# Gates projected feature by token, and the decode softmax by chunk maxima, in a hybrid attention step

### What does this kernel compute?

```python
h = rms_norm(x, norm_w)
q_n, kv_c, kv_s, kv_w, g_n, z_n, q_d, k_d, v_d, z_d = split_proj(h @ w_in)   # 1024 -> 3864 columns
# native sparse attention: 8 query heads of 64, 2 KV heads, three branches
kc, vc = compressed_kv(kv_c)        # one row for each 16 tokens
o_cmp, o_sel = nsa_cmp_sel(...)     # over compressed rows; over the 16 best blocks of 64
o_win = window_attend(...)          # over the last 512 tokens
# differential attention: 8 heads, two softmaxes of 32 dimensions each
p = masked_softmax(q_d @ k_d.T, kpos <= qpos)
a = p[:, :, 0] - lam * p[:, :, 1]
o_d = rms_norm(a @ v_d, diff_out_norm) * (1 - lam_init)
# gates and output
o_n = sum(o_branches * sigmoid(g_n))
y = x + concat([o_n * silu(z_n), o_d * silu(z_d)]) @ w_out
```

### What was edited?

- The inverse root mean squares of the prompt's rows are spread over partitions by four matmuls behind tile 5, and VectorE scales the prompt's transposed input by them, so that tiles from 6 on need no scale when they are kept.
- The gate tiles (20 to 27) are computed feature by token: weights stationary, input moving. The eight turns of the gates are gone.
- The decode scores stay in PSUM: VectorE takes the maximum of each chunk of 512, ScalarE exponentiates the chunk from PSUM to SBUF with that maximum, and factors for each chunk are folded into the weights that turn the probabilities. The last K step moves from behind tile 27 to behind tile 28.
- The compressed scores of the prompt go to banks 0 and 1, as 16 matmuls with a block-diagonal key tile instead of 32.
- The order at the end: the new tokens' gates are computed before the softmax is closed; the window values and the first two V steps come before tile 31.
- Three stores of GpSimd's queue change places.

```diff
-        TURNS = [..., "qn0", "qn1", "qn2", "qn3", "ks", "kw", "z0", "z1", "z2", "z3", "z4", "z5", "z6", "z7"]
+        TURNS = [..., "qn0", "qn1", "qn2", "qn3", "ks", "kw"]
-        K_LATE = (2, 2, 2, 2, 3, 3, 3, 2, 3, 3, 3, 2)
+        K_LATE = (2, 2, 2, 2, 3, 2, 2, 2, 3, 3, 3, 2, 2)
+        Z_TILES = range(20, 28)
+        X_NORMED = 6
+        def tile_home(n):
+            c, t = n // TILES, n % TILES
+            if n in Z_TILES:
+                return z_t(n - Z_TILES[0])
+            return proj[:, t, c * CHUNK:c * CHUNK + width(c)]
...
# TensorE: a tile
                 pe.wait_ge(s("proj_kept"), n - 1)
+                if n == X_NORMED:
+                    pe.wait_ge(s("x_normed"), 1)
                 for k in range(KC):
-                    last = mm(banks[:, 3 + n % 2, 0:width(c)], xt[:, k, P * t:P * t + P], w_ring[:, c % 2, k, 0:width(c)],
-                              start=k == 0, stop=k == KC - 1)
+                    if n in Z_TILES:
+                        of, by = w_ring[:, c % 2, k, P * t:P * t + P], xt[:, k, 0:SEQ]
+                    else:
+                        of, by = xt[:, k, P * t:P * t + P], w_ring[:, c % 2, k, 0:width(c)]
+                    last = mm(banks[:, 3 + n % 2, 0:width(c)], of, by, start=k == 0, stop=k == KC - 1)
...
             tile(5)
             second_layer(1)
+            for t in range(TILES):
+                last = mm(banks[:, 7, P * t:P * t + P], x_rs[:, t:t + 1].broadcast_to([P, P]), ident, start=True, stop=True)
+            last.then_inc(s("rs_spread"), 1)
...
# TensorE: behind tile 16 + i
                 if i == 12:
-                    pe.wait_ge(s("scores_kept"), 8)
+                    pe.wait_ge(s("turned_kept"), N_TURNS)
                     for t in range(TILES):
                         for r in range(GRP):
-                            for g in range(2):
-                                last = mm(banks[:, 6 + g, 32 * (4 * t + r):32 * (4 * t + r) + 32],
-                                          proj[64 * g:64 * g + 64, t, C_QN + P * r:C_QN + P * r + P], p_kc_t[64 * g:64 * g + 64, :],
-                                          start=True, stop=True, tile_position=(64 * g, 0))
+                            at = 64 * (GRP * (t % 2) + r)
+                            last = mm(banks[:, t // 2, at:at + 64], proj[:, t, C_QN + P * r:C_QN + P * r + P], p_kc_t,
+                                      start=True, stop=True)
                 if i == 13:
-                    pe.wait_ge(s("z_done"), TILES)
-                    for k in range(4):
-                        turn_blocks(f"z{k}")
-                if i == 14:
                     pe.wait_ge(s("win_vector"), step("win_probs"))
...
+                if i == 14:
                     pe.wait_ge(s("c_probs"), 1)
...
-                    pe.wait_ge(s("z_done"), 2 * TILES)
-                    turn_blocks("z4")
-                    turn_blocks("z5")
                     pe.wait_ge(s("diff_weights"), 1)
-                    pe.wait_ge(s("c_turned_kept"), 2)
...
-                if i == 15:
                     pe.wait_ge(s("new_proj_used"), 8)
-                    mm(banks[0:DEC, 5, 0:DH], own_rows, own_weights, start=True, stop=True).then_inc(s("own_weighted"), 1)
-                    turn_blocks("z6")
-                    turn_blocks("z7")
+                    mm(banks[0:DEC, 5, 0:DH], own_rows, const("hmap"), start=True, stop=True).then_inc(s("own_weighted"), 1)
+                    pe.wait_ge(s("probs_kept"), 3)
+                    pe.wait_ge(s("win_vector"), step("win_probs_kept"))
+                    pe.wait_ge(s("win_new_in"), 16 * DEC)
...
+                    last.then_inc(s("win_tensor"), 1)
+                    pe.wait_ge(s("probs_kept"), 4)
+                    for v in range(V_EARLY):
+                        v_step(v)
...
# ScalarE
-                last = A(proj[:, t, c * CHUNK:c * CHUNK + width(c)], of, ACT.Copy, scale=x_rs[:, t:t + 1])
+                last = A(to, of, ACT.Copy, scale=x_rs[:, t:t + 1] if n < X_NORMED else 1.0)
...
+            def chunk_exps(i):
+                act.wait_ge(s("chunk_maxed"), i + 1)
+                if i == 4:
+                    act.wait_ge(s("pre_ready"), DEC)
+                A(wide[:, CHUNK * i:CHUNK * i + CHUNK], banks[:, 6 + i % 2, :], ACT.Exp, bias=k_max[:, i:i + 1],
+                  accum_out=k_sums[:, i:i + 1]).then_inc(s("scores_kept"), 1)
...
-                    act.wait_ge(s("diff_max"), 1)
-                    A(scores, scores, ACT.Exp, bias=work[:, 144:145], accum_out=work[:, 145:146]).then_inc(s("diff_exps"), 1)
+                    chunk_exps(7)
+                    act.wait_ge(s("k_maxed"), 1)
+                    A(k_factors, k_max, ACT.Exp, bias=k_top, scale=-1.0).then_inc(s("k_factored"), 1)
...
# VectorE
-            def keep_scores(i):
+            def chunk_max(i):
                 dve.wait_ge(s("k_used"), 8 * i + 8)
-                if i == 4:
-                    dve.wait_ge(s("pre_ready"), DEC)
-                V.tensor_copy(wide[:, CHUNK * i:CHUNK * i + CHUNK], banks[:, 6 + i % 2, :]).then_inc(s("scores_kept"), 1)
+                V.tensor_reduce(k_max[:, i:i + 1], banks[:, 6 + i % 2, :], AX.X, ALU.max, negate=True).then_inc(s("chunk_maxed"), 1)
...
             sum_new(1)
+            dve.wait_ge(s("rs_spread"), 1)
+            dve.wait_ge(s("proj_ready"), X_NORMED)
+            x_prompt = xt[:, :, 0:SEQ]
+            V.tensor_tensor(x_prompt, x_prompt, bc(banks[:, 7, :], KC, 1), ALU.mult).then_inc(s("x_normed"), 1)
             a_hidden(2)
...
-            V.tensor_reduce(work[:, 144:145], scores, AX.X, ALU.max, negate=True).then_inc(s("diff_max"), 1)
```

More of the change, by code:

```diff
@@ L207, in program @@
         ring = sb("ring", [P, 16384])
-        wide = sb("wide", [P, 4104])
+        wide = sb("wide", [P, PAST])
         xt = sb("xt", [P, KC, SEQ + DEC])
@@ L218, in const @@
             return consts[:, at:at + n]
-        d_weights, own_rows, own_weights = work[:, 0:64], work[:, 64:72], work[:, 72:80]
+        own_rows = work[:, 64:72]
         lam_work = work[:, 80:144]
+        k_max, k_sums, k_factors = work[:, 80:89], work[:, 89:98], work[:, 98:107]
+        k_parts, k_top, k_total = work[:, 107:116], work[:, 116:117], work[:, 117:118]
         ident = const("ident")
@@ L240, in program @@
         kc_tmp = proj[:, :, C_VD:COLS]
-        scores = wide[:, 0:PAST + 1]
+        scores = wide[:, :]
         def kc_t(b):
@@ L258, in program @@
         pos_sum = xn[:, 2048:2176].rearrange("p (k e) -> p k e", k=2)
-        p_kc_t, block_row = picked[:, 0:32], small[:, 4:15]
+        p_kc_t, block_row = picked[:, 0:64], small[:, 4:15]
         p_hid = picked[:, 32:96].rearrange("p (k n) -> p k n", k=2)
@@ L743, in _, with v_step @@
                     k_step(n)
+            def v_step(v):
+                b, st = v // 8, v % 8
+                pe.wait_ge(s(f"page_in{st % 4}"), 64 * (K_STEPS // 4 + 2 * b + st // 4 + 1))
+                if st == 0 and b > 0:
+                    pe.wait_ge(s("v_added"), b)
+                for i in range(4):
+                    last = mm(banks[32 * i:32 * i + 32, 7, :], probs_t[:, 4 * st + i, 32 * (b // 4):32 * (b // 4) + 32],
+                              k_ring[:, st % 4, i, :], start=st == 0, stop=st == 7, tile_position=(0, 32 * i))
+                last.then_inc(s("v_used"), 1)
             for i in range(16):
@@ L878, in _ @@
                     last.then_inc(s("win_tensor"), 1)
+                if i == 14:
                     pe.wait_ge(s("c_probs"), 1)
-                    for g in range(2):
+                    for m in range(2):
                         for t in range(TILES):
-                            last = tr(banks[:, 6 + g, P * t:P * t + P], c_exp[:, g, t, :], ident)
+                            last = tr(banks[:, m, P * t:P * t + P], c_exp[:, t, P * m:P * m + P], ident)
                     last.then_inc(s("c_turned"), 1)
-                    pe.wait_ge(s("z_done"), 2 * TILES)
-                    turn_blocks("z4")
-                    turn_blocks("z5")
                     pe.wait_ge(s("diff_weights"), 1)
-                    pe.wait_ge(s("c_turned_kept"), 2)
                     for g in range(PAGES):
@@ L891, in _ @@
                             pe.wait_ge(s("probs_kept"), g // 8 - 1)
-                        last = mm(banks[:, 6 + (g // 8) % 2, 64 * (g % 8):64 * (g % 8) + 64], scores[:, P * g:P * g + P], d_weights,
-                                  start=True, stop=True)
+                        last = mm(banks[:, 6 + (g // 8) % 2, 64 * (g % 8):64 * (g % 8) + 64], scores[:, P * g:P * g + P],
+                                  d_weights[:, g // 8, (g // 4) % 2, :], start=True, stop=True)
                         if g % 8 == 7:
@@ L913, in _ @@
[L913 to L922, removed]
@@ L923, in _ @@
-            last.then_inc(s("win_tensor"), 1)
+                    mm(banks[0:DEC, 5, 0:DH], own_rows, const("hmap"), start=True, stop=True).then_inc(s("own_weighted"), 1)
```

(161 more changed lines are left out.)

61 lines of the change are left out of this document (16 added, 45 removed).

### What does the profiler show before the change?

The page is one execution under the profiler, slowest core; times in us unless marked ns, Lnnn a source line. Parts: engine busy times, 40 slices in busy tenths (PEclk is TensorE's granted clock), DMA queues, the critical chain, the costliest instruction groups (busy, mean ns, idle before and its releaser), DMA issues.

```text
span 787.6 us, 14765 instructions
## 1 busy us (share of the span) xinstructions
PE 730.9 (93%) x4789; PEld 353.5 (45%) x4789; DVE 442.5 (56%) x953; ACT 206.2 (26%) x522; POOL 82.1 (10%) x155
## 2 busy tenths in 40 slices
PE   6999999999999999998999996898897887999997
PEld 2465645354544456443545461344443352433542
DVE  5351350915704357998463828958769656644373
ACT  3011012002010213122233233635456334333200
POOL 0000000000000000020002016500646200000000
PEclk9999999999999999999999997999999976999999
DMA  8897987999898989989797129998999839974621
GB/s 306 232 308 214 345 271 265 321 351 358 296 362 277 378 322 352 374 275 395 254 305 257 37 75 304 330 318 292 267 327 316 291 138 387 367 270 134 265 111 55
DMA packets 134007, 218.59 MB, mean 278 GB/s; under 512 B 17617, under 2 KB 58746, under 8 KB 132714
## 3 DMA queue, kind: packets, MB, share of 16 engines
q1 hardware_dynamic: 113210, 192.62, 71.4%
q0 software_dynamic: 6080, 13.25, 4.9%
q10 hardware_dynamic: 14640, 11.77, 4.8%
HBM read 211.71 MB, written 10.04 MB: 282 GB/s over the span
## 4 chain that ended last, share of the span: by engine, by line
PE 59%; DVE 19%; SPq 8%; DMA 7%; issue 4%; ACT 2%; POOL 0%; ACTq 0%; DVEq 0%
PE banks L633 12%; PE banks L655 12%; SPq L427 7%; DVE att L1871 4%; PE banks L1040 4%; PE banks L909 4%; PE banks L595 4%; DMA proj<-in_cmp_cache 3%; PE banks L1161 3%; PE banks L669 3%; PE banks L980 2%; PE banks L938 2%; PE banks L956 2%; DVE banks L1870 2%; PE banks L973 1%
## 5 line engine op out<-in xcount | busy, mean ns | idle before, releaser
L655 PE MATMUL banks<-ring,xt 128*128 128x512 f32 (+1 forms) x448 | 188.8, 575 | 0.0
L655 PEld LDWEIGHTS banks<-ring,xt 128*128 128x128 f32 x448 | 83.9, 192 | 93.4 <-issue 90.6
L1384 ACT ACTIVATE wide<-banks,att 128x384 f32<-128x384 f32 (+3 forms) x128 | 66.4, 524 | 130.9 <-DVE att L1871 129.8
L633 PE MATMUL banks<-proj,wide 128*64 128x256 f32 x896 | 98.2, 380 | 1.5 <-DMA proj<-in_cmp_cache 1.5
L633 PEld LDWEIGHTS banks<-proj,wide 128*64 128x64 f32 x896 | 63.7, 137 | 38.3 <-DMA proj<-in_cmp_cache 6.0
L909 PE MATMUL banks<-ring,small 128*32 128x512 f32 x512 | 71.2, 636 | 4.1 <-DMA ring<-in_dv_cache 2.5
L1597 DVE TENSOR_SCALAR small<-small 128x510 f32<-128x510 f32 x8 | 3.4, 426 | 121.4 <-ACT small L1229 104.5
L1214 ACT ACTIVATE proj<-banks,x_rs 128x512 f32<-128x512 f32 (+1 forms) x32 | 20.9, 664 | 171.3 <-PE banks L655 142.4
L669 PE MATMUL banks<-ring,small 128*32 128x512 f32 x512 | 61.1, 598 | 2.1 <-DMA ring<-in_dk_cache 2.1
L938 PE MATMUL banks<-proj 64*128 64x384 f32 (+7 forms) x256 | 54.5, 503 | 6.8 <-ACT wide L1384 6.8
L445 POOL DMA_DIRECT2D ring<-in_sel_cache x104 | 54.8, 527 | 33.3 <-issue 29.1
(11 more groups left out here) (361 smaller groups left out, 833.4 us busy)
## 6 DMA issues: line engine op xcount, KB each, us to landing
ring<-in_dk_cache SPq DMA_DIRECT2D x256, 256.0 KB, 5.7
ring<-in_dv_cache SPq DMA_DIRECT2D x256, 256.0 KB, 5.1
proj<-in_cmp_cache SPq DMA_DIRECT2D x144, 128.0 KB, 2.8
ring<-in_w_in SPq DMA_DIRECT2D x6, 2048.0 KB, 12.2
proj<-in_cmp_cache ACTq DMA_DIRECT2D x80, 128.0 KB, 5.3
ring<-in_cmp_cache SPq DMA_DIRECT2D x32, 128.0 KB, 3.9
ring<-in_w_out SPq DMA_DIRECT2D x2, 2048.0 KB, 12.3
out_s_win<-in_win_nat SPq DMA_DIRECT2D x1, 4088.0 KB
```

What stands on the lines that cost most here:

```text
L633: last = mm(to, w1[:, kv, half, lp, :], rows[:, kv, g, lp, :, :, :], start=lp + half == 0, stop=lp == LP - 1 and half == 1, tile_position= ...
L655: last = mm(banks[:, 3 + n % 2, 0:width(c)], xt[:, k, P * t:P * t + P], w_ring[:, c % 2, k, 0:width(c)], start=k == 0, stop=k == KC - 1)
L1384: last = A(e_slot(j, c)[:, 0:n], banks[:, 2 * (j % 2) + c, 0:n], ACT.Exp, bias=row_max[:, j % 4, c:c + 1], accum_out=row_sum[:, j % 4, c:c ...
```

### What were the times without the change?

| | |
|---|---|
| time, median of 3 | 790.84 us |
| the profiled execution: time, span | 789.27 us, 787.6 us |
| TensorE (PE) busy | 730.9 us, 93% |
| TensorE weight load (PEld) busy | 353.5 us, 45% |
| VectorE (DVE) busy | 442.5 us, 56% |
| ScalarE (ACT) busy | 206.2 us, 26% |
| GpSimd (POOL) busy | 82.1 us, 10% |
| read from HBM, written | 211.71 MB, 10.04 MB |
| granted TensorE clock, mean | 0.968 |

### Faster or slower?

Slower: a run takes 0.64% more time than it did.

The changed kernel takes 793.77 us (median of 10 runs, 791.62 to 797.61); the kernel before, over 10 runs, takes 789.06 us (785.42 to 791.97). The ratio is 1.0064 with a 95% interval of 1.0036 to 1.0092: slower by 0.6%. A gain of about 10 us had been forecast.

What follows compares the result with a forecast made beforehand. TensorE was taken as the bound, busy 730.9 us of a 787.6 us span. Terms 5 + 0.7 - 1.1 + 5 + 1.4 + 1 - 2 gave 10 us gained, so 780.8 us, range 775.5 to 786.5.

Steps and rivals of the forecast that it cites:

- priced the V pages by bandwidth: In 481 to 600 us, at DMA share 0.98, TensorE asks for pages earlier than they were filled: 2 us taken back.
- The turns of the gates gone: In TensorE's stream, eight turns of four transposes disappear; the four pairs are worth about 5 us.
- The compressed scores: On TensorE, 32 matmuls in 4.40 us become 16 wider ones in about 3.7 us: 0.7 us gained.
- The spreading of the row scales: On TensorE, four added matmuls that spread the row scales cost about 1.1 us.
- VectorE's 4.42 us for scaling the input: VectorE's scaling of 4096 elements a partition was to fall into a stretch where it is half idle.
- The wait before the third score duo: TensorE's 5.67 us wait, from VectorE inverting gates before the first mask; inversion moves before tile 28, 5 us back.
- The clock behind the compressed scores: Tile 29 took 9.82 us against tile 28's 7.13 as the clock fell; whether it still falls open, half counted, 1.4 us.
- The slow duos behind the wait: Score duos after the third duo's wait ran slowly because of the lowered clock; 1 us expected back.
- The fear of late projection tiles: ScalarE, behind chunk maxima on busy VectorE, delays five tiles a few us each, ending near 796 us; slower given 0.04.

### Why was the prediction wrong?

The main cause of the outcome: the change moved the last two K steps of the decode scores behind tile 28. SyncE's in-order queue issues the first V pages as K steps free the ring, then 56 selection loads that take it about 50 us, then the pages of V step 4. All of this slid, the last pages by 13.1 us, while TensorE came 13.1 us earlier, and it waited 15.9 us for those pages. With the K steps alone put back the kernel took 780.61 us instead of 793.77; with SyncE's 52 ranked loads left out and the K steps late it took 775.28 us.

The step that failed: the prediction gave the K steps' new place no term and priced the V pages by bandwidth. It took a DMA share of 0.98 in 481 to 600 us as what limits V, and counted 2 us; TensorE's waits for V grew from 2.5 to 18.6 us. That share belongs to the stage behind the projection. While the queue issues the selection loads the share is 0.14 at 38 to 40 GB/s (440 to 460 us of the changed kernel), and what was scarce was the queue's time to issue. The kernel before shows the same, and its trace was there to be read:

```profile
440.00:450.00 10.00, 9.61 (x35) 4.84 (x33) 8.49 (x18) 2.75 (x5) 0.00 (x0) 1.00 0.13 37
```

The prediction never looked at the queue's order, nor at how much delay it could bear. In the kernel before the selection run ended at 469.1 us, just when the first V steps (468.26 us, 1.92 us for two) freed a slot, so any delay of the run delays the pages behind it. TensorE asked for them at 486.65 us, 16.8 us after the first was issued. In the four kernels where it waited, V step 4 started 6.6 to 7.9 us behind that issue. By these figures an estimated 9 to 10 us were to spare. The change used them up from both sides: the pages were issued 13.1 us later and TensorE came 13.1 us earlier, 26.2 us together, and less the 10 that is about the 15.9 us of the wait. The other runs fit the same sum. With the K steps put back TensorE came 17.0 us earlier and the pages 4.2 us, 12.8 us net, and it waited 3.2 us. With the K steps moved and nothing else changed the pages were issued 22.7 us later and TensorE came 7.7 us later, 15.0 us net, and it waited 5.1 us.

The Trainium skill, "DMA: Bandwidth & Descriptors", section "Anatomy of one DMA — SWDGE (gpsimd) path", says that a DMA's wait on a semaphore happens on the issuing sequencer before dispatch. The section is on GpSimd's path; for SyncE's queue the trace agrees: SyncE's queue waited 10.4 us for one K step, and 56 loads that had no need of that K step stood behind it. The same page of the Trainium skill, section "Issuing engines are not separate DMA queues", says that the sequencer's time to start a DMA "is usually small relative to the DMA itself". Here it is not small: a 32 KB load is issued each 0.88 us and has landed 2.0 us after its issue (median), and 52 of them held the queue for 46 us, in which the DMA engines were 14% busy (440 to 460 us, before other queues' loads join). The measurement decides.

The other terms, point by point:

- The turns of the gates gone, 5 us: right. From start to start of the instructions they took 4.9 us, 0.8 us of waits among them, and the swapped gate tiles cost 7.0 to 7.1 us as before.
- The compressed scores, 0.7 us: 4.40 us became 3.79, 0.6 us. The spreading of the row scales, 1.1 us: 1.06 us. VectorE's 4.42 us for scaling the input delayed nobody.
- The wait before the third score duo, 5 us back: mis-sized. The gates' inversion did leave that place, but the wait went from 5.67 us (and 0.76 before the next duo) to 0.59 and 2.58 us. The first scores themselves come behind tile 31, and VectorE clears a buffer (0.91 us) that it may touch only then; its first mask starts at 464.31 us, and mask, maximum, exponential and scaling fill the pipeline duo by duo. 3.3 us came back.
- The clock behind the compressed scores, half of 2.7 us: it came back whole. Tile 29 took 9.82 us and now takes 7.08, and 7.08 to 7.09 us in the three runs with the change and an edit. The granted clock in 430 to 440 us was 0.67 before and is 1.00 now.
- The slow duos behind the wait, 1 us: 0.7 us came back at the third duo (1.65 us before, 0.92 now) and was lost again behind the wait for V, which is longer: the granted clock is 0.50 in it, and the V step behind it took 1.94 us against 1.06 at full clock (1.61 in the kernel before).
- Not in the sum at all: the store of the compressed rows moved ahead in GpSimd's queue, from 353.33 to 314.77 us. The turns kd2 and kd3 used to wait 1.7 and 0.9 us for ScalarE's copies, which waited for that store, and the new tokens' matmuls behind them took 2.88 us instead of 1.90. Against this stands a new wait of 1.2 us for the ranking, which belongs to the K steps' new place: it is gone when they are put back. Together some 2.4 us.
- The fear of late projection tiles by ScalarE's new place behind the chunk maxima: no such wait shows.

From the start of tile 28 (419.76 us before, 417.14 after) to the turns in front of the wait the kernel before needs 66.1 us and the changed one 55.6. The difference of 10.5 us is, to 0.2 us, 4.9 for the turns, 0.7 for the compressed scores, 2.6 for tile 29, 3.3 for the wait before the duos and 0.7 for the third duo, less 1.9 us for the two K steps that now stand behind tile 28. The other 2.6 us of the lead of 13.1 stand already at tile 28: 1.9 are these same K steps, which come later; the last 0.7 are, as far as is known, the store's 2.4 us less the spreading and what the executions differ by (in the two runs with selection loads left out, tile 28 starts at 416.14 and 418.15 us).

With the K steps put back the lead at these turns is 17.0 us (468.82 against 485.82). Of the 3.9 us more, 2.4 are there by the last turns before tile 20 (313.88 against 316.31 us), where the two programs still agree, and 1.2 are the wait for the ranking. At the end 8.1 us remain (788.68 to 780.61). The wait for the pages takes 3.2 us. Another 4.6 us go in the stretch from V step 4 to V step 8: it needs 18.0 us, at a granted clock of 0.64, where the kernel before needs 13.4 at 0.96. The granted clock was 0.50 in 470 to 480 us and 0.70 in 480 to 490. Waits for V outside the long one add little (3.2 us in all against 2.5). That the 780.61 us equal the forecast of 780.8 is chance in part: terms that were missing and terms too large cancelled.

### What carries over to other kernels?

When a change moves the last use of a buffer, read the DMA queue that waits for it as a program of its own: what stands behind that wait in order, how long that takes to issue, and who needs the first load behind it. Price a run of small loads by the interval between their issues, not by their bytes. Then add up how much later that first load is issued and how much earlier the engine comes, and compare the sum with the slack in the trace before: here 13.1 and 13.1 us against about 10. Gains beyond the slack are not kept unless the queue is made earlier too. Issuing the selection loads ahead of the pages that wait for the last K steps may do that; it was not tried.

### What did the runs show of the hardware?

The interval between issues of the ranked selection loads on SyncE's queue was 0.88 us (52 in 45.95 us), though the DMA instruction itself took 0.473 us in the median and a load landed 2.0 us after its issue in the median. The rest lies between these instructions; the program reads block numbers into registers there, and how the time divides was not measured.

The granted clock fell behind the compressed scores only in the kernels that compute them with 32 matmuls of 64x32 (tile 29: 9.82 us before, 8.83 us in the kernel before with the K steps moved); in the four with the 16 wider ones that tile stood at 7.08 to 7.09 us. TensorE had been busy without a gap: 10.00 of 10 us in 420 to 430 us of the kernel before, and the granted clock was 0.67 in the 10 us behind. That the form of these matmuls is the cause was not tested by itself.
